# Reading an expert's block bound inside the block loop instead of between two experts

## Chip, core and metric

The kernel runs on one core of one Trainium2 chip. The metric is the device time of one execution in microseconds (us). Engines are named as in the profile: PE is TensorE's matmuls, PEld its weight loads, PEldq its sequencer (register, branch and wait instructions), DVE is VectorE, ACT is ScalarE, POOL is GpSimd, SP is SyncE, which issues the weight transfers.

## What is computed

The reference is a trunk of two layers over 512 tokens of width 1024. Each layer has a mixer (attention and convolution in layer 0, differential attention in layer 1) and then a mixture of experts; a final RMS norm closes it. Only the mixture of experts matters here. Each token goes to two of 32 experts:

```python
# 512 tokens, 32 experts in 4 groups, two experts per token
expert_id = g_idx[:, None] * MOE_PER_GROUP + e_idx
...
def expert_block(args):
    xblk, e = args
    return (jax.nn.silu(xblk @ w1[e]) * (xblk @ w3[e])) @ w2[e]
```

w1 and w3 are 1024 x 512 for each expert and w2 is 512 x 1024, all in float32, so an expert has three pieces of 2 MB, and a layer's experts have 192 MB. How many tokens an expert gets depends on the data.

## The kernel before

The tokens of an expert are put into blocks of 32 slots. The router counts them and writes the number of blocks that lie ahead of each expert into `blkI`, a row of 33 integers in SBUF; entry 32 is the total. Expert `e` owns the blocks from `blkI[e]` up to `blkI[e + 1]`, and every expert has at least one. On these inputs layer 0 has 45 blocks and layer 1 has 50.

The code of the experts on TensorE is `experts` in the tensor part. It runs an outer loop `i` of three rounds with ten experts written out in each (`UNROLL`), and two more experts, 30 and 31, after it. Each written-out expert is one call of `expert`, which holds an inner loop over that expert's blocks, from register `b0` to register `b1`. The bounds come from `block_start` (L835 to L837): a register load of one entry of `blkI`, with the register arithmetic for the address and a check of the value. Before each inner loop `expert` reads `b1`; it then returns it, and the next expert takes it as its `b0`. So between two experts TensorE's sequencer executes one such read, and at the start of each round of `i`, and of the two last experts, two.

One block is, in order: the wait for the pieces w1 and w3 of the expert and for the block's tokens; the first product, `L860`, eight steps `k` of eight matmuls (four column groups times two matrices); the sums of the block before it into the tokens, `L829`, for token tiles 0 and 1; transposes (`L820`, `L872`), with the gate computed by ScalarE and VectorE between them; the second product, `L879`; and the token sums of tiles 2 and 3 (`L829` again).

Ten pieces of 2 MB fit into SBUF. SyncE refills them in the order of the experts: the up pieces of expert `e` wait for a semaphore of the second product of expert `e - 4` or of the first product of expert `e - 3`, by SyncE's own copies of the block bounds. The other engines run their own loops over all blocks of the layer and never read the bounds of one expert.

TensorE executes its instructions in the order in which they are written; its sequencer hands matmuls to the array's queue and executes register instructions itself.

Of the kernel before, what the change touches and what calls it, by code (L numbers as in the profile page):

```python
# [13 lines left out]
TT, KD = T // P, D // P  # L14
# [7 lines left out]
NG, NPG, NE = 4, 8, 32  # L22
# [9 lines left out]
UNROLL = 10  # L32
# [25 lines left out]
def build(nc, x, consts, params, bucket, norm_final, ev_w_in, ev_w_out, od_w_in, od_w_out, w1, w3, w2, out):  # L58
# [9 lines left out]
    with ctx:  # L68
# [227 lines left out]
        def slot_of(e, j):  # L296
            return (3 * e + j) % PIECES

        def landed(l, e, j):

            k, use = slot_of(e, j), (3 * e + j) // PIECES + 1
            before = len(range(k, 3 * NE, PIECES)) - (k in (slot_of(NE - 1, 0), slot_of(NE - 1, 1)))
            return s_piece[k], 16 * (use + l * before)
# [257 lines left out]
        def _(pe):  # L561
# [252 lines left out]
            def experts(l):  # L814
                pe.wait_ge(s_tabs, l + 1)

                def row_transposes(parts):

                    for a in parts:
                        last = pe.transpose(B[0][:, a * P:a * P + P], xs[:, a * P:a * P + P], ident)  # L820
                    return last

                def token_sums(t, waits=(), bank=4):

                    for part in (yhi, ylo):
                        for q in range(NQ):
                            if part is yhi and q in waits:
                                pe.wait_ge(*waits[q])
                            last = pe.matmul(B[bank + q][:, t % 2 * DQ:t % 2 * DQ + DQ], Sm[q * SLOT:q * SLOT + SLOT, t * P:t * P + P],  # L829
                                             part[q * SLOT:q * SLOT + SLOT, :], start=part is yhi, stop=part is ylo)  # L830
                    if t % 2:
                        last.then_inc((s_sum, s_sumd)[t // 2][l], 1)

                def block_start(e, i=0):

                    at = slice(e, e + 1) if isinstance(i, int) else bass.ds(pe.snap(UNROLL * i + e), 1)
                    return pe.snap(pe.value_load(blkI[0:1, at], min_val=0, max_val=NBLK))  # L837

                def expert(e, b0, i=0):

                    static = isinstance(i, int)
                    b1 = block_start(e + 1, i)

                    def wait_piece(j):

                        piece, count = landed(l, e, j)
                        pe.wait_ge(piece, count if static else 16 * 3 * UNROLL // PIECES * i + count)

                    with pe.Fori(b0, b1) as b:
                        final = e == NE - 1  # L850
                        if not final:
                            for j in range(2):
                                wait_piece(j)
                        pe.wait_ge(s_xT[l], b + 1)
                        for ks in ((range(KD // 2), range(KD // 2, KD)) if final else (range(KD),)):
                            if final:
                                pe.wait_ge(s_last[0 if 0 in ks else 1], 32 * (l + 1))
                            for k in ks:
                                for q in range(NQ):
                                    last = pe.matmul(B[1][q * SLOT:q * SLOT + SLOT, 0:HH], xT[:, k, :],  # L860
                                                     WU[slot_of(e, q // 2)][:, k, q % 2 * HH:q % 2 * HH + HH], start=k == 0, stop=k == KD - 1)
                        last.then_inc(s_g1[l], 1)
                        pe.wait_ge(s_ylo[l], b + 1)
                        pe.wait_ge(s_sel1[l], b + 1)
                        token_sums(0, {0: (s_add[l], 8 * b + 1)})
                        token_sums(1)
                        pe.wait_ge(s_xcp[l], b + 4)
                        row_transposes((0,))
                        pe.wait_ge(s_tabs, l + 1)
                        pe.wait_ge(s_h[l], b + 1)  # L870
                        for a in range(2):
                            last = pe.transpose(B[2][:, 2 * a * SLOT:2 * (a + 1) * SLOT], hh[:, a * P:a * P + P], ident[0:2 * SLOT, 0:2 * SLOT])  # L872
                        last.then_inc(s_htr[l], 1)
                        row_transposes((1,)).then_inc(s_xtr[l], 1)
                        wait_piece(2)
                        pe.wait_ge(s_hT[l], b + 1)
                        for k in range(FK):
                            for q in range(NQ):
                                last = pe.matmul(B[3][q * SLOT:q * SLOT + SLOT, 0:DQ], hT[:, k, :], WD[slot_of(e, 2)][:, k, q * DQ:q * DQ + DQ],  # L879
                                                 start=k == 0, stop=k == FK - 1)  # L880
                        last.then_inc(s_g2[l], 1)
                        token_sums(2, {0: (s_add[l], 8 * b + 3), 2: (s_add[l], 8 * b + 5)})
                        token_sums(3)
                    return b1

                pe.wait_ge(s_xcp[l], 3)
                row_transposes((0, 1)).then_inc(s_xtr[l], 1)
                with pe.Fori(0, NE // UNROLL) as i:
                    start = block_start(0, i)
                    for e in range(UNROLL):  # L890
                        start = expert(e, start, i)
                start = block_start(NE // UNROLL * UNROLL)
                for e in range(NE // UNROLL * UNROLL, NE):
                    start = expert(e, start)
                tot = pe.snap(pe.value_load(blkI[0:1, NE:NE + 1], min_val=NE, max_val=NBLK))
                pe.wait_ge(s_ylo[l], tot + 1)
                pe.wait_ge(s_sel1[l], tot + 1)
                pe.wait_ge(s_xT[l], tot + 1)
                pe.wait_ge(s_xcp[l], tot + 4)
                for odd in range(2):  # L900
                    pe.wait_ge(s_xg[odd][l], 16 * (tot >> 1) + 32)
                token_sums(0, bank=0)
                token_sums(1, bank=0)
                token_sums(2, {0: (s_add[l], 8 * tot + 1)})
                token_sums(3)

            for l in range(DEPTH):
                (mixer0, mixer1)[l]()
                router(l)
                experts(l)  # L910
# [878 lines left out]
```

## Time and profile before

| | us |
|---|---|
| median of 3 runs | 1588.81 |
| lowest and highest run | 1586.23, 1588.99 |
| span of the profiled execution, first to last instruction | 1582.5 |
| TensorE matmuls busy | 1312.7 (83%) |
| VectorE busy | 929.5 (59%) |
| ScalarE busy | 543.9 (34%) |
| GpSimd busy | 354.7 (22%) |
| experts of layer 0, first to last product | about 270 to 727 |
| experts of layer 1 | about 1061 to 1558 |

Times inside the profile count from the start of the span. The page gives the share of busy time over the whole span, which averages stages with different limits, so the experts are read stage by stage: which stretches have the transfers at their full rate, and in which of these TensorE waits for them; then, inside a stretch, what stands between the last matmul of one block and the first of the next. An idle time whose releaser is "issue" is one in which the profile shows nothing that the engine waits for: its sequencer is busy with instructions of its own.

### The profile page before, as it was taken

What the parts mean: (1) busy time and instruction counts of PE and PEld (TensorE: products, weight loads), DVE (VectorE), ACT (ScalarE), POOL (GpSimd) and SP (SyncE); (2) the same over time, 40 slices, a digit from 0 to 9 for tenths busy, and PEclk for the clock granted to TensorE, in tenths of its full rate; (3) what the DMA queues carried; (4) which work ended last, traced back from release to release, by engine and by line L of the source; (5) the groups of instructions that cost most, each with busy time, mean ns of one, the idle gap of its engine ahead of it and who ended that gap; (6) DMA issues with size and microseconds to landing.
All of it is one profiled execution on the core that took longest, in us unless ns stands there. A gap on an engine that the chain in (4) does not pass through costs nothing.

```text
span 1582.5 us, 40680 instructions
## 1 busy us (share of the span) xinstructions
PE 1312.7 (83%) x16222; PEld 862.1 (54%) x16223; DVE 929.5 (59%) x1890; ACT 543.9 (34%) x1026; POOL 354.7 (22%) x455
## 2 busy tenths in 40 slices
PE   7998995897977697697999799958859987579994
PEld 6875683554544454355888346835425554346552
DVE  5476635675655565377323896357536774437675
ACT  4517723332322232134223576233213332213332
POOL 4020003333332332132000001033223332213333
PEclk9999996998998999898999999969989999889997
DMA  4313058999999999992323112689999499997972
GB/s 170 108 55 140 2 208 313 416 429 427 427 429 427 428 428 427 429 395 85 111 100 106 35 36 102 249 300 415 429 427 427 191 429 428 426 429 327 427 304 78
DMA packets 60462, 455.63 MB, mean 288 GB/s; under 512 B 6340, under 2 KB 7936, under 8 KB 27056
## 3 DMA queue, kind: packets, MB, share of 16 engines
q1 hardware_dynamic: 53712, 439.01, 67.5%
q0 software_dynamic: 4896, 8.41, 1.5%
q10 hardware_dynamic: 1728, 6.29, 1.0%
q8 instruction: 107, 1.75, 0.4%
q14 instruction: 19, 0.16, 0.0%
HBM read 452.34 MB, written 6.32 MB: 290 GB/s over the span
## 4 chain that ended last, share of the span: by engine, by line
PE 62%; DMA 24%; DVE 5%; issue 5%; ACT 2%; POOL 0%; SPq 0%; DVEq 0%; POOLq 0%; ACTq 0%
DMA wu<-in_w 23%; PE bank L400 18%; PE bank L860 18%; PE bank L879 7%; PE bank L829 5%; PE bank L634 2%; PE bank L723 1%; PE bank L735 1%; PE bank L872 1%; ACT hT L1145 1%; PE bank L820 1%; PE bank L699 1%; PE bank L688 1%; PE bank L578 1%; DVE X L1556 1%
## 5 line engine op out<-in xcount | busy, mean ns | idle before, releaser
L860 PE MATMUL bank<-wu,xT 128*32 128x256 f32 x6080 | 392.7, 415 | 145.5 <-DMA wu<-in_w 91.2
L1556 DVE TENSOR_TENSOR X<-bank,X 128x512 f32<-128x512 f32 x776 | 480.4, 681 | 5.8 <-PE bank L829 2.8
L860 PEld LDWEIGHTS bank<-wu,xT 128*32 128x32 f32 x6080 | 214.6, 119 | 296.5 <-issue 208.1
L1672 POOL TENSOR_SCALAR Sm<-CT,tgc 128x512 fp32r<-128x512 f32 x96 | 151.0, 1573 | 598.5 <-PE bank L829 598.5
L879 PE MATMUL bank<-wd,hT 128*32 128x256 f32 x3040 | 184.0, 381 | 19.1 <-ACT hT L1145 18.8
L1563 DVE TENSOR_TENSOR hh<-bank,sgate 64x256 f32<-64x256 f32 x95 | 40.4, 426 | 257.0 <-ACT sgate L1143 257.0
L365 DVE TENSOR_TENSOR wlo<-raw,whi 128x512 fp32r<-128x512 f32 (+1 forms) x112 | 76.2, 692 | 131.4 <-ACT whi L357 131.3
L1143 ACT ACTIVATE sgate<-bank 64x256 f32<-64x256 f32 x95 | 35.8, 377 | 326.7 <-PE bank L860 326.7
L879 PEld LDWEIGHTS bank<-wd,hT 128*32 128x32 f32 x3040 | 106.9, 109 | 68.5 <-issue 34.0
L1150 ACT ACTIVATE yhi<-bank,tgc 128x256 fp32r<-128x256 f32 x95 | 45.0, 474 | 271.6 <-PE bank L829 271.6
L1659 POOL DMA_INDIRECT xg<-hn_dram,icol x102 | 112.2, 1100 | 77.8 <-POOL icol L1656 77.8
L829 PE MATMUL bank<-yhi,Sm 32*128 32x256 f32 x1552 | 122.6, 330 | 7.8 <-DMA xg<-hn_dram,icol 5.0
L829 PEld LDWEIGHTS bank<-yhi,Sm 32*128 32x128 f32 x1552 | 75.3, 184 | 86.6 <-DVE X L1556 52.2
L1143 ACT ACT_TABLE_LOAD x95 | 121.9, 1283 | 1.6
L357 ACT ACTIVATE whi<-raw 128x512 fp32r<-128x512 f32 (+1 forms) x112 | 67.8, 615 | 151.9 <-PE bank L400 142.5
L1570 DVE SCALAR_TENSOR_TENSOR ylo<-bank,tgc,yhi 128x256 fp32r<-128x256 f32 x95 | 46.0, 484 | 122.3 <-ACT yhi L1150 122.3
L829 PE MATMUL bank<-ylo,Sm 32*128 32x256 f32 x1552 | 102.0, 277 | 0.0
L400 PE MATMUL bank<-whi,hi 128*128 128x512 f32 x224 | 89.5, 400 | 0.6 <-DVE lo L1196 0.6
L400 PE MATMUL bank<-whi,lo 128*128 128x512 f32 x224 | 87.4, 390 | 0.0
L400 PE MATMUL bank<-wlo,hi 128*128 128x512 f32 x224 | 87.3, 390 | 0.0
L400 PE MATMUL bank<-hi,whi 128*128 128x512 f32 x208 | 81.1, 390 | 0.9 <-DVE lo L1196 0.9
L400 PE MATMUL bank<-lo,whi 128*128 128x512 f32 x208 | 80.9, 389 | 0.0
(229 smaller groups left out, 1657.6 us busy)
## 6 DMA issues: line engine op xcount, KB each, us to landing
wu<-in_w SPq DMA_DIRECT2D x124, 2048.0 KB, 33.7
wd<-in_w SPq DMA_DIRECT2D x64, 2048.0 KB, 34.2
raw<-in_od_w_in SPq DMA_DIRECT2D x12, 1024.0 KB, 4.9
wu<-in_w SPq DMA_DIRECT2D x8, 1024.0 KB, 17.3
raw<-in_ev_w_in SPq DMA_DIRECT2D x6, 1024.0 KB, 5.2
raw<-in_ev_w_out SPq DMA_DIRECT2D x4, 1024.0 KB, 7.8
hn_dram<-HN ACTq DMA_DIRECT2D x8, 512.0 KB, 6.1
raw<-in_od_w_out SPq DMA_DIRECT2D x4, 1024.0 KB, 9.9
```

Source lines behind the costliest of these rows:

```text
L357: act.activation(chunked(whi[:, u % 4, 0:w], G, False), chunked(raw[:, c % 2, k % 4, 0:w], G, True), ACT.Copy).then_inc(s_uhi, 1)
L365: dve.tensor_tensor(chunked(wlo[:, u % 4, 0:w], G, False), chunked(raw[:, c % 2, k % 4, 0:w], G, True), chunked(whi[:, u % 4, 0:w].bitcast ...
L400: last = pe.matmul(b, lhsT, rhs, start=(k == 0 and n == 0), stop=(k == KD - 1 and n == 2))
L829: last = pe.matmul(B[bank + q][:, t % 2 * DQ:t % 2 * DQ + DQ], Sm[q * SLOT:q * SLOT + SLOT, t * P:t * P + P], part[q * SLOT:q * SLOT + SLO ...
L860: last = pe.matmul(B[1][q * SLOT:q * SLOT + SLOT, 0:HH], xT[:, k, :], WU[slot_of(e, q // 2)][:, k, q % 2 * HH:q % 2 * HH + HH], start=k == ...
L879: last = pe.matmul(B[3][q * SLOT:q * SLOT + SLOT, 0:DQ], hT[:, k, :], WD[slot_of(e, 2)][:, k, q * DQ:q * DQ + DQ], start=k == 0, stop=k == ...
L1143: act.activation(sgate[2 * SLOT:P, :], B[1][0:2 * SLOT, 0:HH], ACT.Silu).then_inc(s_sg[l], 1)
L1150: act.activation(yhi[:, :], B[3][:, 0:DQ], ACT.Copy, scale=tgc[:, 1:2]).then_inc(s_yev[l], 1)
L1556: dve.tensor_tensor(xq, B[bank + q][:, :].rearrange("p (t c) -> p t c", t=2), xq, ALU.add).then_inc(signal, 1)
L1570: dve.scalar_tensor_tensor(out=ylo[:, :], in0=B[3][:, 0:DQ], scalar=tgc[:, 1:2], in1=yhi[:, :].bitcast(F32), op0=ALU.mult, op1=ALU.subtrac ...
L1659: pool.indirect_dma_start(out=xg[:, odd, :], out_offset=None, in_=hn_dram[l].rearrange("t (q c) -> (t q) c", q=NQ), in_offset=bass.Indirec ...
L1672: pool.tensor_scalar(Sm[:, :], iotaT, tgc[:, 0:1], None, ALU.is_equal).then_inc(s_sel1[l], 1)
```

## The change

`expert` gets both bounds of its expert as arguments and reads the end of the next one, `b2`, for the call after it. The read stands inside the block loop, behind step 6 of the eight steps 0 to 7 of the first product, so it is executed in every block of the expert, each time with the same value. The last expert of a round and the last of all (`ahead` false) read nothing. At the start of a round, and of the two last experts, two bounds are read in a row, as before.

```diff
-                def expert(e, b0, i=0):
+                def expert(e, b0, b1, i=0, ahead=True):
 
                     static = isinstance(i, int)
-                    b1 = block_start(e + 1, i)
+                    b2 = None
...
                                     last = pe.matmul(B[1][q * SLOT:q * SLOT + SLOT, 0:HH], xT[:, k, :],
                                                      WU[slot_of(e, q // 2)][:, k, q % 2 * HH:q % 2 * HH + HH], start=k == 0, stop=k == KD - 1)
+                                if ahead and k == KD - 2:
+                                    b2 = block_start(e + 2, i)
...
-                    return b1
+                    return b1, b2
...
                 with pe.Fori(0, NE // UNROLL) as i:
-                    start = block_start(0, i)
+                    bounds = block_start(0, i), block_start(1, i)
                     for e in range(UNROLL):
-                        start = expert(e, start, i)
-                start = block_start(NE // UNROLL * UNROLL)
-                for e in range(NE // UNROLL * UNROLL, NE):
-                    start = expert(e, start)
+                        bounds = expert(e, *bounds, i, e < UNROLL - 1)
+                rest = NE // UNROLL * UNROLL
+                bounds = block_start(rest), block_start(rest + 1)
+                for e in range(rest, NE):
+                    bounds = expert(e, *bounds, 0, e < NE - 1)
```

The first place is TensorE in the first product of expert 0 of a round, the end of step 6 and step 7 (`wu_69` and `wu_71` are the pieces w1 and w3, each row has the matmuls of two column groups; ISA rows are register arithmetic and the check):

```order
 L860 MATMUL bank<-wu_69,xT 32x256 x2
 L860 MATMUL bank<-wu_71,xT 32x256 x2
+L837 ISA
+L837 TENSOR_LOAD blkI
+L837 ISA x2
 L860 MATMUL bank<-wu_69,xT 32x256 x2
 L860 MATMUL bank<-wu_71,xT 32x256 x2
```

Four instructions of the sequencer stand between the matmuls of step 6 and those of step 7, once per block.

The second place is TensorE between expert 0 and expert 1 of a round: the end of the inner loop (L849, one instruction that counts and the branch) and the start of the next.

```order
 L849 REGISTER_ALU
 L849 COMPARE_AND_BRANCH
-L837 ISA
-L837 TENSOR_LOAD blkI
-L837 ISA x2
 L849 UNCONDITIONAL_BRANCH
 L849 ISA
```

The same four instructions have left the way from one inner loop to the next; the loop's own set-up stays.

The third place is the way from the end of the outer loop (L888 before, L890 now) into expert 30, as it stands in the changed kernel.

```order
L849 REGISTER_ALU
L849 COMPARE_AND_BRANCH
L890 REGISTER_ALU
L890 COMPARE_AND_BRANCH
L837 TENSOR_LOAD blkI
L837 ISA x2
L837 TENSOR_LOAD blkI
L837 ISA x2
L849 UNCONDITIONAL_BRANCH
L854 REGISTER_ALU
```

Here nothing moved: two bounds are read in a row, as in the kernel before.

## Rows read from the trace of the kernel before

**Rows 1.** The page: GB/s of all transfers in 40 equal slices.
```profile
GB/s 170 108 55 140 2 208 313 416 429 427 427 429 427 428 428 427 429 395 85 111 100 106 35 36 102 249 300 415 429 427 427 191 429 428 426 429 327 427 304 78
```
**Rows 2.** Waits over the span: engine, line, releaser: us, times, longest.
```profile
PE bank L860 <- issue: 54.2, 44, 8.0
```
**Rows 3.** Stretches: us, busy by engine, granted clock, DMA share, GB/s.
```profile
270.00:665.50 395.50, 313.74 (x5016) 185.84 (x5016) 232.30 (x418) 108.39 (x192) 117.01 (x158) 0.93 1.00 425
665.50:727.00 61.50, 56.40 (x924) 35.06 (x924) 39.92 (x72) 17.72 (x33) 18.15 (x25) 0.97 0.73 307
...
1232.00:1255.40 23.40, 22.48 (x384) 13.61 (x384) 18.12 (x33) 8.05 (x14) 8.65 (x11) 1.00 0.14 57
...
1414.30:1558.00 143.70, 133.24 (x2236) 84.94 (x2240) 101.06 (x182) 45.58 (x82) 48.14 (x64) 0.99 0.78 324
```
**Rows 4.** Timeline of PE: start, us, work [idle before it and its releaser].
```profile
288.76 0.29 PE L829 MATMUL bank<-ylo,Sm 32*128 32x256 f32 x4
289.71 3.66 PE L860 MATMUL bank<-wu,xT 128*32 128x256 f32 x64 [0.66 <-issue]
...
1423.54 0.28 PE L829 MATMUL bank<-ylo,Sm 32*128 32x256 f32 x4
1423.78 3.79 PE L860 MATMUL bank<-wu,xT 128*32 128x256 f32 x64
```
**Rows 5.** Line 837, 288 to 290 us: ns min/median/max, first and last start.
```profile
L837 PEldq FUSED_REGOPS  x2: 46/101/156, 288.6 to 289.0; - x2
L837 PEldq TENSOR_LOAD <-blkI x1: 299/299/299, 288.7 to 288.7; - x1
L837 PEldq SEQ_ASSERT  x1: 18/18/18, 289.2 to 289.2; - x1
```
**Rows 6.** Chain that ended last, end of layer 0's experts: start, us, what.
```profile
683.83 0.66 issue
...
718.12 0.49 issue
```
**Rows 7.** The same chain, middle of layer 1's experts.
```profile
1218.92 0.71 issue
```
**Rows 8.** The same chain, last part of layer 1's experts.
```profile
1464.46 0.66 issue
...
1473.19 0.67 issue
...
1481.93 0.71 issue
...
1498.75 0.65 issue
...
1531.58 0.67 issue
...
1549.91 0.45 issue
```
**Rows 9.** The wait that stands behind the first product, 289 to 294 us.
```profile
L864 PEldq EVENT_SEMAPHORE  x1: 51/51/51, 291.9 to 291.9; - x1
```
**Rows 10.** Timeline of PE: blocks that began when their piece landed.
```profile
619.53 6.50 PE L860 MATMUL bank<-wu,xT 128*32 128x256 f32 x64 [5.87 <-DMA wu<-in_w]
...
665.56 5.69 PE L860 MATMUL bank<-wu,xT 128*32 128x256 f32 x64 [6.67 <-DMA wu<-in_w]
...
1414.31 5.08 PE L860 MATMUL bank<-wu,xT 128*32 128x256 f32 x64 [5.16 <-DMA wu<-in_w]
```
**Rows 11.** Timeline of SP: the transfers issued last in layer 1.
```profile
1527.27 2.01 SPq L455 DMA_DIRECT2D wu<-in_w  x4
```
**Rows 12.** Branches of the inner loop (L849) and the outer loop (L888), whole span.
```profile
L849 PEldq COMPARE_BRANCH  x95: 67/76/252, 279.4 to 1557.8; - x95
...
L888 PEldq COMPARE_BRANCH  x6: 73/6072/6462, 383.8 to 1539.9; - x6
```
**Rows 13.** The page: the queue that brings instructions: packets, MB, share.
```profile
q8 instruction: 107, 1.75, 0.4%
```

## The prediction

> **What bounds the kernel now.** I read the transfers' rate over the span first, then the waits by line, then stretches of the experts' stages, and last the chain that ended last, piece by piece. The rate shows two plateaus near 428 GB/s, from about 280 to 700 us and again in layer 1, with a dip at 191 GB/s in slice 32 and lower slices at the end [rows 1]. So most of the experts' time is set by the weights that stream in. The first product stood idle for 54.2 us in 44 places for "issue", that is, for TensorE's own sequencer [rows 2]. That is what a moved register read can touch at all, and the question is how much of it lies on the path.
>
> The stretches answer that [rows 3]. From 270 to 665.5 us the transfers are at share 1.00 and 425 GB/s: whatever TensorE saves there it gives back at the next landing, as at 619.53 and 665.56 [rows 10]. From 665.56 to 727 the chain has no transfer: TensorE sets the end of layer 0. In layer 1 the transfers run dry from 1232 to 1255.4 (share 0.14), because the ten pieces in SBUF are full and SyncE waits for TensorE to finish blocks; that time is lost to the transfers, and so what TensorE saves in the chain that ends this gap counts. From there to 1414 the rate is 426 to 429 GB/s again [rows 1] and a landing starts the block at 1414.31 [rows 10]. From there to 1558 TensorE sets the pace (share 0.78).
>
> **What one read between two experts costs.** At 288.76 the last token sums of an expert start and end 0.29 later, at 289.05; the next first product starts at 289.71: 0.66 us idle, "issue" [rows 4]. In the same place between two blocks of one expert the sums end at 1423.82 and the first product has begun at 1423.78: no idle time [rows 4]. The difference between both places is the read. Its instructions lie from 288.6 to about 289.25 (46, 299, 156 and 18 ns with the gaps between them) [rows 5], exactly in that hole. What stays between two experts is a branch that falls through and the next loop's set-up, against a taken branch in a repeat. Branches of the inner loop take 67 to 252 ns, median 76 [rows 12], so a boundary without the read should not be longer than a repeat. I take the whole idle time as saved: 0.65 to 0.71 for each. From both sides: 0.45, the shortest hole [rows 8], if part of it is the set-up that stays, and 0.75, if a fall-through is a little quicker than a repeat.
>
> **Which of them are on the path.** End of layer 0: 0.66 at 683.83 and 0.49 at 718.12, together 1.15 [rows 6]. The start of the two last experts lies between them; two reads still stand in a row there, so nothing is saved. Middle of layer 1: from a landing in the first round of the outer loop the chain runs over that loop's branch back and two experts of four and five blocks to the end of the gap in the transfers at 1255.4 [rows 3]; one read between these two is removed, 0.71 at 1218.92 [rows 7]. The dry transfers resume that much earlier, and the landing that starts the block at 1414.31 comes earlier by it. End of layer 1: 0.66, 0.67, 0.71, 0.65 and 0.67 are 3.36, with 0.45 before the last expert 3.81 [rows 8]; the pair of reads before expert 30 stays. The sum is 1.15 + 0.71 + 3.81 = 5.67 us. The bounds for one read give 9 x 0.45 = 4.1 and 9 x 0.75 = 6.8. The rest of the 54.2 us lies before landings, or is the outer loop's branch and its paired reads, and gives nothing.
>
> Would a transfer be late instead at the end? The last pieces of layer 1 are issued at 1527.27 [rows 11] and their expert starts at 1550.36 (1549.91 + 0.45, [rows 8]): 23 us for 4 MB of up pieces, which at 428 GB/s need about 10 us, and 5 more for the down piece. The issue moves earlier with TensorE. So no landing takes the place of the saved time there.
>
> **What the added reads cost.** Each block now executes the read between steps 6 and 7, for all experts but the last of a round and the last of all. I cost it at nothing, and the cover is the queue of matmuls that the sequencer has handed over before it gets there. The wait that stands behind all eight steps was executed at 291.9 in the block that began at 289.71 [rows 4, 9], though that first product ended at 293.37. With 3.66 us for 64 matmuls and about 0.38 for one, they start about 0.052 us apart, so some 42 of the 64 had started and some 22 stood in the queue: 22 x 0.052, about 1.1 us of work ahead (an estimate from these rows). Behind step 6 the sequencer should be about as far ahead. The read with its gaps holds it for about 0.75 [rows 5]. So about 0.35 us of cover is left, no more. The read itself did not wait for the array to be empty: it started at 288.7 and took 299 ns while sums were still running until 289.05 [rows 4, 5]. Behind the read wait step 7 and, behind that, the sums at L829, which start only when the first product has drained; no other engine waits for the sequencer. Bounds: nothing, if the cover holds; about 0.70 per read, the hole of today [rows 8], if it doesn't, since the trace of before never shows a read behind a full queue. I take nothing, by the row at 291.9.
>
> Nothing else moves: no transfer, no semaphore and no instruction of another engine. SyncE reads its own bounds.
>
> **The clock.** A block that begins after a landing runs its first product partly at 1.2 GHz: 5.08, 5.69 and 6.50 us [rows 10] against 3.66 at 2.4 GHz. The idle time ahead of most landings stays the same; where blocks without waits came before, as ahead of 619.53, it grows by the reads saved there. A half-clocked block could become longer or shorter; three landings hand over to TensorE (665.56, 1414.31 and the one in the middle of layer 1), and the one at 1414.31 could lose 6.50 - 5.08 = 1.4 or gain as much. I take 0 and put 1.5 us either way into the range.
>
> **Rivals.**
> 1. The cover fails and the read shows in every block: slower. Added reads on the path are 4 at the end of layer 0 (experts 28 and 30, two blocks each), 9 in the nine blocks that lead to 1255.4, and 15 after 1414.31, 28 in all. It decides at 5.67 / 28 = 0.20 us uncovered per read; at the full 0.70 it is 28 x 0.70 - 5.67 = +13.9, 1602.7. For it: the cover of 0.35 is an estimate, and no row shows a read with matmuls of the same product queued behind it. Against it: the queue at 291.9, and a load that runs beside matmuls.
> 2. The gain is lost to no change: reads partly uncovered (0.1 each gives +2.8), a longer half-clocked block, or boundaries nearer 0.45. That leaves 1586 to 1591.
> 3. The inner loop's branch has to fetch its target: slower. Instructions arrive in packets of 16 KB, 1.75 MB in 107 [rows 13]. A loop body of a block has 264 matmuls and weight loads and about a dozen others, four more now. The outer loop's branch back costs up to 6.46 us, while none of the 95 inner branches took over 0.252 [rows 12]. If the longer body made one expert's loop pay that, three repeats on the path would give 3 x 6.1 = 18, 1601. The Trainium skill, "Runtime: NRT & Kernel Launch", section "Instruction fetch mechanics", speaks against the change here: a taken branch whose target is outside the current window of two 16 KiB pages forces a fetch of the target page. By that rule a body grown by four instructions could fall out for one expert in some places. The same section gives TensorE a larger buffer of 128 KiB, by which nothing would change. The trace bears out the cost of a far branch, 6.07 median, and no such cost for any inner loop.
>
> The Trainium skill, "DMA: Bandwidth & Descriptors", section "Latency and other measured facts", names a floor of about 600 ns for a tensor_load. The read here took 299 ns, so the measurement decides; by 600 ns a removed read would save 0.3 more, 8.4 in all, as an estimate.
>
> **How the numbers follow.** The profiled span is 1582.5 us and the median 1588.81, so 6.3 lie around the span. 1582.5 - 5.7 = 1576.8, and with 6.3 it is 1583.1 us. The forecast's own range, with the bounds per read, the clock and the spread of the runs, is 1580 to 1586. What a measurement of this kernel can tell from no change is about 0.2%, 3.2 us, so under 1585.6 is faster. Chances: forecast 0.68, rival 2 0.17, rival 1 0.12, rival 3 0.03. From these: faster 0.68, same 0.17, slower 0.15. The range takes in the forecast and nearly all of rival 2, 1580 to 1590, and leaves out the slower cases and a little on both sides, about 0.2.
>
> **What would show it.** If right, the first product of a new expert starts without idle time, as in a repeat, the "issue" total of L860 falls from 54.2 to about 29 (some 38 of the 44 places are single reads of about 0.67), the added reads run at about two thirds of a first product, and that product still takes 3.66 us. Wrong, if the first product of a block with a read is longer (4.3 would be the full price), if an idle time stays at the boundaries, if inner branches of about 6 us appear, or if a landing stands where a boundary was after 1414.

## The result, and the profile after

The changed kernel takes 1577.99 us (median of 4 runs, 1577.01 to 1578.92) against 1587.52 for the kernel before beside it; the ratio is 0.9942, with a 95% interval from 0.9928 to 0.9956. It is faster, by about 9 us, and lies 2.0 us below the predicted range.

The profiled execution has a span of 1575.3 us against 1582.5. The waits over the span (engine, line, releaser, us, times, longest) answer to [rows 2]:

```profile
PE bank L860 <- DMA wu<-in_w: 91.2, 20, 8.1
```

That is the kernel before, and this the changed one:

```profile
PE bank L860 <- DMA wu<-in_w: 101.9, 22, 7.5
PE bank L860 <- issue: 37.7, 10, 7.7
```

Of the 44 places where the first product stood behind TensorE's own sequencer 10 are left, and the wait for pieces has grown: part of what was saved ahead of a landing became a longer wait for it. The "issue" total is 37.7 and not the 29 that the prediction named. One pause at the outer loop's branch in layer 0 accounts for most of that; before it was put down to a transfer, and after it to "issue":

```profile
392.32 5.77 PE L860 MATMUL bank<-wu,xT 128*32 128x256 f32 x64 [8.10 <-DMA wu<-in_w]
```

```profile
393.19 5.49 PE L860 MATMUL bank<-wu,xT 128*32 128x256 f32 x64 [7.63 <-issue]
```

Two more of the ten places are in one block of layer 0, whose product starts at 304.31 and is broken up behind its 55th matmul:

```profile
308.38 0.40 PE L860 MATMUL bank<-wu,xT 128*32 128x256 f32 x1 [0.85 <-issue]
309.15 0.64 PE L860 MATMUL bank<-wu,xT 128*32 128x256 f32 x8 [0.37 <-issue]
```

The read of this block begins at 308.4, so the 0.85 ahead of it is not the read; what held the sequencer there is not shown ("issue" says only that the profile shows no wait). Behind it no matmul was queued any more, and the read was not covered. The product took 5.5 us and not 3.66. The next block waits for its pieces all the same (315.12, 0.92 us), so this costs nothing here. The timeline of TensorE between two experts answers to [rows 4] (start, us, work, and in brackets idle time before it):

```profile
1460.97 0.28 PE L829 MATMUL bank<-ylo,Sm 32*128 32x256 f32 x4
1461.19 3.66 PE L860 MATMUL bank<-wu,xT 128*32 128x256 f32 x64
```

The token sums of an expert end at 1461.25 and the first product of the next one has begun at 1461.19: the hole of 0.66 is gone, and the product still takes 3.66. The read now stands in the middle of that product, as the rows of its line from 1461.2 to 1465 us show (ns min/median/max, first and last start):

```profile
L837 PEldq FUSED_REGOPS  x2: 46/98/151, 1463.0 to 1463.4; - x2
L837 PEldq TENSOR_LOAD <-blkI x1: 300/300/300, 1463.1 to 1463.1; - x1
L837 PEldq SEQ_ASSERT  x1: 18/18/18, 1463.6 to 1463.6; - x1
```

It runs from 1463.0 to 1463.6, while the matmuls go on to 1464.85. In the chain that ended last, the end of layer 1's experts shows what is left of [rows 8]:

```profile
1461.26 3.59 PE bank L860 x64
...
1469.27 3.62 PE bank L860 x64
...
1477.31 3.59 PE bank L860 x64
...
1533.64 1.51 issue
...
1543.23 1.84 PE bank L860 x29
```

The five holes between 1464 and 1532 and the one before the last expert have no successor; the pair of reads before expert 30, 1.51, stays. (The window of this view ends inside the last product, so it has 29 of its 64 matmuls.) At the end of layer 0, against [rows 6]:

```profile
683.80 3.59 PE bank L860 x64
...
699.86 1.45 issue
...
717.46 3.59 PE bank L860 x64
```

Cut at the starts of the same first products, the two spans compare so (lengths in us; the predicted column has the sums of the prediction):

| stretch | before | after | difference | predicted |
|---|---|---|---|---|
| start to the last block of layer 0 that a landing starts (665.56, 665.32) | 665.56 | 665.32 | -0.24 | 0 |
| from there to the last first product of layer 0 | 53.05 | 52.07 | -0.98 | -1.15 |
| from there to the first one of layer 1 (its mixer) | 342.39 | 341.57 | -0.82 | 0 |
| layer 1, eleven blocks to the outer loop's branch | 123.82 | 123.05 | -0.77 | 0 |
| layer 1, eight blocks, transfers run dry | 66.95 | 65.93 | -1.02 | -0.71 |
| layer 1, to the landing at 1414.31, 1410.91 | 162.54 | 162.97 | +0.43 | 0 |
| layer 1, to the last first product | 136.05 | 132.25 | -3.80 | -3.81 |
| to the end | 32.1 | 32.1 | 0.0 | 0 |

The three stretches for which the prediction counted holes lose 5.80 us together, where 5.67 were forecast. Another 1.6 come from two stretches that were forecast at nothing: layer 1's mixer, where nothing was edited, and its first eleven blocks, where six holes were closed ahead of landings. Two kernels below show that these six holes are not what pays. The mixer's first work is 32 transposes at line 602, after a pause of TensorE at the switch of layers. Before:

```profile
736.50 6.08 PE L602 MATMUL bank<-CT,HN 128*128 128x128 f32 x32 [5.54 <-DVE HN L1179]
```

After:

```profile
735.29 5.15 PE L602 MATMUL bank<-CT,HN 128*128 128x128 f32 x32 [5.06 <-DVE HN L1182]
```

They begin 17.9 us after the last first product of layer 0 in both, but take 0.93 less. Stretches that begin 11.0 and 21.0 us behind that product show why (us, busy time of PE, PEld, DVE, ACT and POOL, granted clock, DMA share, GB/s). Before:

```profile
729.61:730.61 1.00, 0.44 (x16) 0.39 (x16) 1.00 (x2) 0.00 (x0) 0.00 (x0) 1.00 1.06 412
739.60:741.30 1.70, 1.70 (x10) 1.70 (x9) 1.70 (x4) 0.00 (x0) 0.00 (x0) 0.50 0.00 0
```

After:

```profile
728.39:729.39 1.00, 0.68 (x13) 0.39 (x9) 1.00 (x2) 0.00 (x0) 0.00 (x0) 0.50 1.06 412
738.40:740.10 1.70, 1.70 (x18) 1.70 (x17) 1.70 (x4) 0.39 (x1) 0.00 (x0) 1.00 0.00 0
```

In the second row of each TensorE still runs at 1.2 GHz before the change and already at 2.4 GHz after it: the same work, with the clock back some 1.9 us earlier in it. The first rows, 11 us behind the same product, show that the clock also fell earlier after the change: it is already at 1.2 GHz there, while the last short token sums run between waits, where before it is still at 2.4. So the whole slow stretch came earlier, and less of it fell on the transposes.

The first product of layer 1 shows the like: 5.94 us before, 5.41 after. The refill of the next pieces waits for it, and the landing that starts the last of the eleven blocks (1166.98, now 1164.55) comes 0.39 earlier counted from it. The other 0.38 of the 0.77 lie behind that landing, where the first product, which begins at 1.2 GHz, takes 5.52 us and no longer 5.85.

### The profile page after: what moved, and what is told of

It reads as the page before. It is cut to its first block, busy times and chain, and to the rows that moved or that the text cites. A ratio compares the mean times of both kernels' runs of the same rounds, so it can differ in the third digit from the quotient of the medians.

```text
span 1575.3 us, 40795 instructions
## 1 busy us (share of the span) xinstructions
PE 1311.5 (83%) x16222; PEld 856.1 (54%) x16223; DVE 929.1 (59%) x1890; ACT 543.5 (34%) x1026; POOL 354.5 (23%) x455
## 4 chain that ended last, share of the span: by engine, by line
PE 61%; DMA 27%; DVE 5%; issue 4%; ACT 3%; POOL 0%; SPq 0%; DVEq 0%; POOLq 0%; ACTq 0%
DMA wu<-in_w 26%; PE bank L400 19%; PE bank L860 17%; PE bank L881 7%; PE bank L829 5%; PE bank L634 2%; PE bank L723 1%; PE bank L735 1%; PE bank L874 1%; ACT hT L1148 1%; PE bank L820 1%; PE bank L699 1%; PE bank L688 1%; PE bank L578 1%; DVE X L1559 1%
## 5 line engine op out<-in xcount | busy, mean ns | idle before, releaser
L860 PEld LDWEIGHTS bank<-wu,xT 128*32 128x32 f32 x6080 | 209.9, 119 | 295.0 <-issue 198.3
```

## Experiments

Theory A: the holes pay only on the nine places of the path, 5.7 us, and what the measurement has above that is something else (how executions differ, or the clock). Theory B: the other holes, ahead of landings, pay as well.

**The same two kernels again.** No edit.

> The kernel before, once more and unchanged, timed against itself. Theory A (only the nine holes on the path pay, 5.7 us, and the rest of the measured 9.5 us is how single executions differ): its times spread over 3 to 5 us with a profile whose span differs from 1582.5 by up to 3 us, in places that the change doesn't touch. Theory B (the holes pay in more places than I counted, in every execution): its times stay within 1 us of 1587.5 and its trace shows the same stretches as before.

> The changed kernel, once more and unchanged, for a second trace and a tighter ratio. Theory A: 1578 to 1582, ratio 0.995 to 0.997. Theory B: 1577 to 1579, ratio 0.993 to 0.995.

> The changed kernel unchanged, beside these two on the same chip and for a third trace. 1577 to 1580, ratio 0.994 to 0.996; the last first product of layer 0 to the first of layer 1 takes 341.3 to 341.7 us if that shortening belongs to the change, or anywhere from 341.3 to 342.7 if it is how an execution falls.

The kernel before, against itself: 1587.04 us median of 12 runs from 1584.75 to 1589.46, ratio 1.0008 (0.9997 to 1.0018). The runs of before that went beside the experiments have medians of 1586.14, 1586.56 and 1586.34 in three groups, and reach from 1583.5 to 1590.0. So 1588.81, the median of three runs from which the prediction started, was some 2.5 us high. The changed kernel: 1579.06 with ratio 0.9952 (0.9939 to 0.9965), and 1577.95 with 0.9945 (0.9931 to 0.9959). Its second and third trace have the transposes at 5.20 and 5.17 us and the mixer's stretch at 341.35 and 341.94; the second trace of before has 6.05 and 342.06. The 341.94 lies outside the 341.3 to 341.7 that I had expected, so the mixer's stretch alone does not part the two kernels clearly. Together with the eleven blocks behind it, it does: 466.21 and 466.12 us in the two traces of before, 464.62, 464.53 and 464.77 in the three of the changed kernel. So A was right that executions differ by several us, but they do not account for the difference of the two kernels, which repeats.

**One layer at a time.** The new calls stand under a condition on the layer (`l == 0` in the second kernel), the other layer reads as before.

```diff
+                if l == 1:
+                    with pe.Fori(0, NE // UNROLL) as i:
+                        bounds = block_start(0, i), block_start(1, i)
...
+                else:
+                    with pe.Fori(0, NE // UNROLL) as i:
+                        start = block_start(0, i)
+                        for e in range(UNROLL):
+                            start = expert(e, start, block_start(e + 1, i), i, False)[0]
...
```

> The read moves into the block loop in layer 1 alone; layer 0 reads between two experts as before. Theory A: layer 1 holds 4.5 of the 5.7 us, so about 4.5 us faster than before. Theory B: layer 0's holes pay more than the 1.15 that I gave them, so this kernel keeps less than half of the 9.5 us, 3 to 5 us faster, and the change in layer 0 must be worth 4 us or more. Were the whole gain in layer 1, it would be about 9 us faster.

> The read moves into the block loop in layer 0 alone; layer 1 reads between two experts as before. The nine holes alone give 1.15 us here, ratio 0.999. If the earlier end of layer 0 also brings the half-clocked start of layer 1's mixer and of its first block forward, as the two traces of the changed kernel have it against two of before (0.8 us each), it is 2.5 to 3 us, ratio 0.998, and the stretch from the last first product of layer 0 to the first of layer 1 takes about 341.5 us instead of 342.2.

Layer 1 alone: 1581.48, ratio 0.9968 (0.9957 to 0.9980), about 5.1 us, near the 4.5 of the holes. Layer 0 alone: 1582.65, ratio 0.9975 (0.9964 to 0.9986), 3.9 us with an interval from 2.2 to 5.7, where the holes have 1.15. So the part that the prediction had not forecast belongs to the change in layer 0. In its trace the transposes of layer 1's mixer take 5.10 us, the mixer's stretch is 341.54 and the eleven blocks behind it take 122.99, though their reads stand between the experts as before; in the trace of layer 1 alone, with the same six holes closed, they are 6.05, 342.22 and 123.92, as before. So what these two stretches gain comes with the end of layer 0 and not with the holes inside them.

**The removed reads put back, all of them.** The value is not used.

```diff
                         bounds = expert(e, *bounds, i, e < UNROLL - 1)
+                        if e < UNROLL - 1:
+                            block_start(e + 2, i)
...
                     bounds = expert(e, *bounds, 0, e < NE - 1)
+                    if e < NE - 1:
+                        block_start(e + 2)
```

> The changed kernel with the read between two experts put back as well (its value is not used): the added reads stay, the removed ones return. Theory A and B with covered reads: within 1 us of the kernel before, since only the holes cost. If the added reads cost something hidden, x per read on the path, it is 28 x slower than before (0.1 us would be 2.8). If the gain came from something else than the holes, such as where the code lies, it stays faster than before.

1585.76, ratio 0.9997 (0.9989 to 1.0006): no gain is left and nothing is lost, within the 1 us or so that the interval leaves. The added reads cost nothing that shows, and the gain goes with the holes.

**Put back off the path, and on it.** The same edit, at some experts only.

```diff
+                        if e in ((0, 1, 2, 3, 4, 5, 6, 7), (1, 2, 3))[l]:
+                            block_start(e + 2, i)
```

> The changed kernel with an unused read put back between two experts at the places that I held to be off the path: in layer 0 behind the first eight experts of every round, in layer 1 behind the second, third and fourth of every round, 33 of the 56 removed reads. Theory A (only the nine holes pay): as the changed kernel, 1578 to 1579, within 1 us of it. Theory B (holes ahead of landings pay too, and make up what the gain has over 5.7 us): 2 us or more above the changed kernel.

```diff
+                        if e in ((8,), (0, 4, 5, 6, 7, 8))[l]:
+                            block_start(e + 2, i)
...
                     bounds = expert(e, *bounds, 0, e < NE - 1)
+                    if e < NE - 1:
+                        block_start(e + 2)
```

> The counterpart: unused reads put back at the places on the path, in layer 0 behind the ninth expert of every round and behind expert 30, in layer 1 behind the first and the fifth to ninth of every round and behind expert 30; the other holes stay closed. Theory A: 5.8 us above the changed kernel, about 1584.5, so 1 to 2 us below before if the rest of the gain is the clock's. Theory B: only about 4 us above the changed kernel at most.

With 33 reads back off the path the kernel takes 1577.2 us, ratio 0.9938 (0.9925 to 0.9952), the same as the changed kernel beside it. Its trace has the holes, in the stretch of layer 1 where the transfers run at full rate:

```profile
1257.63 3.66 PE L860 MATMUL bank<-wu,xT 128*32 128x256 f32 x64 [0.69 <-issue]
1266.37 3.66 PE L860 MATMUL bank<-wu,xT 128*32 128x256 f32 x64 [0.66 <-issue]
1275.14 3.66 PE L860 MATMUL bank<-wu,xT 128*32 128x256 f32 x64 [0.69 <-issue]
```

and they cost nothing: from 1247.94 in the changed kernel and from the same product here, 162.97 us pass up to the next block that a landing starts, in both. With the reads back on the path it takes 1587.19, ratio 1.0004 (0.9995 to 1.0013): the whole gain is gone, though 33 of the holes, all off the path, are still closed. Theory B falls. (The other 14 of the 23 reads put back here lie off the path too; no kernel parts them from the nine.) My own number for this kernel was off: I expected 1584.5, since I counted only the nine holes. Its transposes at the start of layer 1's mixer are back at 5.93 us, and the mixer's stretch with the eleven blocks at 466.05, so the clock's share of the gain went with the holes at the end of layer 0.

**How much a read may take before it shows.** Two reads in a row, and one read earlier in the product:

```diff
                                 if ahead and k == KD - 2:
                                     b2 = block_start(e + 2, i)
+                                    block_start(e + 2, i)
```

> Two reads in a row behind step 6 in every block instead of one. With about 1.1 us of queued matmuls as cover and 0.75 us per read, the second is uncovered by 0.3 to 0.4: the first product at full clock takes 3.95 to 4.05 instead of 3.6, and 28 such blocks on the path give 8 to 11 us more than the changed kernel, about 1587 to 1590. If the cover were much deeper than I estimated, the first product stays at 3.6 and the time at 1579. If a read were never covered, each would have cost 0.7 already in the changed kernel, which its trace excludes.

```diff
-                                if ahead and k == KD - 2:
+                                if ahead and k == 0:
```

> The read stands behind step 0 instead of step 6. The queue has only the 8 matmuls of step 0 then, 8 x 0.052 = 0.4 us of work, so about 0.35 to 0.45 of the read shows in every block that runs at full clock: first product near 4.0, 28 x 0.4 = 11 us more than the changed kernel, near 1590 and slower than before. If where it stands did not matter, 1579.

Two reads: 1582.67, ratio 0.9976 (0.9967 to 0.9985), 3.8 us above the changed kernel of the same chip by the ratios. The first product:

```profile
1464.25 3.84 PE L860 MATMUL bank<-wu,xT 128*32 128x256 f32 x64
```

It is 0.18 longer than 3.66, not 0.3 to 0.4. The reads of this product, in the rows of its line:

```profile
L837 PEldq FUSED_REGOPS  x3: 51/151/151, 1466.0 to 1467.2; - x3
L837 PEldq TENSOR_LOAD <-blkI x2: 300/301/302, 1466.1 to 1466.8; - x2
L837 PEldq SEQ_ASSERT  x2: 18/18/18, 1466.7 to 1467.4; - x2
```

The two hold the sequencer from 1466.0 to 1467.4, about 1.4 us, since the second has one address instruction less. With 0.18 of it uncovered, the cover at step 6 is about 1.2 us (an estimate from these rows), where I had estimated 1.1: one read has about 0.5 to spare, not 0.35. Behind step 0: 1588.31, ratio 1.0016 (1.0007 to 1.0025), slower than before and about 10 us above the changed kernel, as expected. The timeline shows the product in two pieces:

```profile
1460.79 0.75 PE L860 MATMUL bank<-wu,xT 128*32 128x256 f32 x8
1461.69 3.23 PE L860 MATMUL bank<-wu,xT 128*32 128x256 f32 x56 [0.15 <-issue]
```

The eight matmuls of step 0 run out before the read is done; from 1460.79 to 1464.92 are 4.13 us, and most first products at full clock take 4.0. The same instructions cost nothing behind step 6 and 0.3 to 0.6 per block behind step 0. That the cover is the queue of matmuls is shown by this pair.

**The pairs of reads too.** The last expert of a round also reads ahead, and experts 30 and 31 take their bounds from it:

```diff
-                        bounds = expert(e, *bounds, i, e < UNROLL - 1)
-                rest = NE // UNROLL * UNROLL
-                bounds = block_start(rest), block_start(rest + 1)
-                for e in range(rest, NE):
+                        bounds = expert(e, *bounds, i)
+                for e in range(NE // UNROLL * UNROLL, NE):
                     bounds = expert(e, *bounds, 0, e < NE - 1)
```

> The changed kernel, and the last expert of a round also reads ahead, so that experts 30 and 31 take their bounds from it: the two pairs of reads at the end of the layers go. Their holes are 1.45 in layer 0 and 1.51 in layer 1, both where TensorE sets the pace: 2.9 us less than the changed kernel, about 1576, ratio to before 0.9935. If the holes were the outer loop's branch and not the reads, less than 1 us.

1576.84, ratio 0.9937 (0.9925 to 0.9949): the fastest median of that group and clearly below before, but not clearly below the changed kernel, whose intervals overlap it. The holes did go; the chain at the end of layer 0 and of layer 1:

```profile
702.00 0.15 issue
...
1535.36 0.17 issue
```

against 1.45 and 1.51. The stretch at the end of layer 0 is 1.4 us shorter than in the changed kernel and that of layer 1 about 1.2. But the transposes of layer 1's mixer take 5.81 us here, and the mixer's stretch with the eleven blocks 465.73 against 464.62: with this end of layer 0 the clock came back late again, and some 1.1 us of the gain were given back.

## Why the prediction was right or wrong

- **What bounds the kernel, and which holes are on the path:** right. 33 of the holes that were held to be off the path cost nothing when they were put back; the 23 with the nine on the path took the whole gain.
- **What one hole is worth:** right. The three stretches lost 5.80 us against 5.67. A closed hole gave a little more than its idle time, since a product now begins some 0.04 to 0.07 us before the sums ahead of it have ended: from 710.05 to 718.61 were 8.56 us with the hole of 0.49, and from 709.38 to 717.39 are 8.01. By such distances the nine places gave 6.2 us, and other blocks of the three stretches, such as those behind landings with a longer first product, took back 0.4. So that the sum came out so near to 5.67 is partly luck; it lies well inside the bounds of 4.1 and 6.8.
- **The added reads at nothing:** right on the path, with a little more cover than estimated, 1.2 us and not 1.1. The load took 300 ns beside running matmuls. In the block at 304.31 the queue had run dry for a reason that is not shown, and there the read was not covered.
- **"The clock ... I take 0":** this step failed. I looked for the clock at the three landings, where it changed little: the first products after them went from 5.69 to 5.95, from 5.85 to 5.52 and from 5.08 to 5.21 us. It paid at the switch of layers, 0.8 us in layer 1's mixer and 0.8 in its first eleven blocks, 1.6 us together. I had left that place out because nothing is edited there. Both stretches together, from the last first product of layer 0 to the outer loop's branch in layer 1, part the traces. They take 466.05 to 466.93 us wherever layer 0 ends as before (before twice, layer 1 alone, all reads back, reads back on the path) and behind step 0, where the reads are not covered (466.43). They take 464.40 to 464.77 in all six traces in which layer 0's last holes are closed and its pair of reads stays (the change three times, layer 0 alone, reads back off the path, two reads), and 465.73 without the pairs. The 32 transposes alone part them less well: 5.93 to 6.41 us in the first group with 6.19 behind step 0, 5.10 to 5.20 in five of the six, but 6.54 with two reads, whose first product of layer 1 in turn takes only 5.14. So it is not simply "earlier is better". Why the clock falls and returns where it does was not tried and stays open.
- **"1582.5 - 5.7 = 1576.8, and with 6.3":** the base failed as well. The changed kernel's profiled run took 1577.14 us with a span of 1575.3, so 1.8 us lie around the span; in the runs of the kernel before beside the experiments it was 1.8 to 3.0, never 6.3. The profile of before was a quick execution, and the median of three runs a high one; runs of before beside the experiments have medians near 1586.3. From there 5.7 us less is 1580.6, inside the range. It took both errors to leave it: from the high base 1.6 us more give 1581.5, and from the lower one without them it is 1580.6, both inside 1580 to 1586.
- **What is left.** Of the 5.1 us between forecast and measurement some 2.5 are the base and 1.6 the clock after layer 0. About 0.4 lie outside the span, 2.3 us on average in the kernel before and 1.8 in the changed one. That is not the holes, since the kernels with the reads put back, all of them or those on the path, have 1.8 too; what it is stays open. The rest is within what the runs can tell: the three ratios of the changed kernel have intervals of about 2 us either way.
- **Rivals.** The uncovered read did not come on the path; put behind step 0 it did, and then the kernel was slower than before, as that rival said. A gain lost to no change did not come, nor did the fetch of a far branch. Branches of the inner loop after the change:

```profile
L849 PEldq COMPARE_BRANCH  x95: 67/76/257, 279.3 to 1550.6; - x95
```

  against at most 252 ns in [rows 12]. By the window of two 16 KiB pages in the Trainium skill, "Runtime: NRT & Kernel Launch", section "Instruction fetch mechanics", a few branches could have paid for a fetch; the trace has none in a loop of this length and agrees with the larger buffer that the section gives TensorE. No transfer took the place of the saved time at the end of layer 1.

## What to carry to other kernels

In this kernel an instruction that the sequencer executes itself cost its full time when the engine's queue had run dry, as between two loops, and nothing when enough matmuls were queued ahead of it. Move it behind a long run of matmuls, and count how much queued work covers it: here one read, about 0.7 us, was hidden behind seven steps and not behind one, and two were not quite hidden behind seven. Count only the holes in stretches where no transfer sets the pace; take the base of a forecast of a few us from many runs, and leave room for the clock at the next pause (here 1.6 us) even where nothing is edited.

## What the runs showed of the hardware

- A register load by TensorE's sequencer takes about 300 ns both in an idle hole and beside running matmuls (296 to 490 before, 297 to 494 after), and does not wait for the queued matmuls to end.
- TensorE's sequencer was ahead of the array by about 1.2 us behind 56 of 64 float32 matmuls that take 3.66 us together (an estimate from the two reads that hold it for 1.4 us and lengthen the product by 0.18).
- After the pause at the switch of layers, the same 32 transposes took 5.1 to 6.5 us, by when the granted clock went from 1.2 to 2.4 GHz. With about 1 us less work ahead of the pause, the clock fell and returned some 1.9 us earlier, and the transposes took 0.9 us less.
